# Sums of squares gathered on GpSimd, and a key projection with both weight halves side by side, in the latent stage of a two-layer trunk

## The chip, the cores and the metric

The kernel runs on one core of a Trainium2 chip, in one launch. The metric is device time in microseconds (us), and of several executions the median. Engines are named as in the profile: PE is TensorE (PEld its weight loads), DVE is VectorE, ACT is ScalarE, POOL is GpSimd, SP is SyncE, which only issues transfers here.

## The reference

The program is a trunk of two layers over 1024 latent tokens and 256 context tokens, model width 1024, in float32. The first layer (convolution and mLSTM) is not touched. The second is latent attention; what the change concerns is its input projection and its two norms:

```
s_ctx = split_cols(u_ctx @ w_in, [384, 256, 64, 2048])     # q, kv, k_r, z
s_lat = split_cols(u_lat @ w_in, [384, 256, 64, 2048])
def rms_norm(x, g):
    return x * rsqrt(mean(square(x), axis=-1) + 1e-6) * g
kv  = rms_norm(kv_c, kv_norm) @ w_ukv                       # context and latent tokens
q   = rms_norm(q_c, q_norm) @ w_uq                          # latent tokens only
k_r = apply_rope(k_r, cos, sin)                             # latent tokens
y   = (attention(q, kv, k_r) * silu(z)) @ w_out
```

`q_c` has 384 columns, `kv_c` 256, `k_r` (the rotary keys, shared by all heads) 64, `z` (the gate) 2048.

## The kernel before

Products are made in float32 quality out of two halves: an operand is rounded to a high part (ScalarE, `w_high`, `u_high`) and the rest is its low part (VectorE, a subtraction, `w_low`, `u_low`). `mm3` (lines 40 to 42) then adds high x high, high x low and low x high in PSUM.

The latent stage computes the projection transposed: a weight tile of up to 128 columns is the stationary operand, the tokens stream past it in three chunks (`CHUNKS`: 0 is the 256 context tokens, 1 and 2 are 512 latent tokens each), and eight products over the model width (`KD`), times three for the halves, add up in one PSUM bank. One such unit is an op `(t, j)`: weight tile `t`, chunk `j`. Tiles 0 and 1 are kv, 2 to 4 are q, 5 is the rotary keys (64 columns wide), 6 to 21 the gate z. `L_WORK` fixes the order of ops for all engines:

```
L_WORK = [(0, 0), (1, 0), (0, 1), (1, 1), (2, 1), (0, 2), (1, 2), (2, 2)]
L_WORK += [(t, j) for t in (3, 4) for j in (1, 2)] + [(5, 0), (5, 1), (5, 2)]
L_WORK += [(t, j) for t in range(6, 6 + AH) for j in (1, 2)]
```

The first two ops are woven into the end of the stage before (its output projection, `Output`, whose last token tile is normed and transposed meanwhile). Each engine runs its own instruction list in order and waits on semaphores. Five PSUM banks (`L_RING`) turn round: op number m may start when op m - 5 has been read. Three weight slots (`L_SLOTS`) turn round: tile t is loaded by SyncE when the last op of tile t - 3 is done, then split by ScalarE (`w_high`) and VectorE (`w_low`) at the place that `next_split` gives.

The norm needs the sum of squares over the latent columns, which lie across partitions. For each of the twelve q and kv ops, ScalarE (`Latent.evacuate`) writes the squares of the bank to one of two buffers `sq` and then a plain copy to `lat_q` or `lat_kv`; TensorE (`Latent.sum_squares`, line 1700) multiplies the squares with a matrix of ones, in plain float32, which sums over partitions and adds up over tiles. It does so behind the next op. The five results (kv for three chunks, q for two) go through a logarithm and an exponential on ScalarE (`log`, `norm`), then VectorE multiplies and splits the normed latents (`norm`, lines 1897 and 1900). The kv norm stands at op (2, 2) in the lists of both engines, the q norm at (4, 2). At (5, 2) `turned` rotates the keys. Gate ops are evacuated by a tanh on ScalarE and a multiplication on VectorE, which releases the bank (`free_d`). The gate tiles reuse `lat_q` and so wait for the q norm. SyncE stores them, and loads the first four head weights behind the first of those stores, when norm and rotation are done (`HEADS_LOAD`).

Of the kernel before, what the change touches and what calls it, by code (L numbers as in the profile page):

```python
# [1246 lines left out]
def stage_out(nc, a, keep, layer, out=None, block=None, latent=None, tail=None):  # L1247
# [10 lines left out]
    with ExitStack() as ctx:  # L1258
# [214 lines left out]
        def _(pe):  # L1473
# [87 lines left out]
class Latent:  # L1561


    def __init__(self, nc, a, keep, s, at, pj, ss):
# [3 lines left out]
        self.a_free = numbered(op for op in L_WORK if self.kind_of(op) != "z")  # L1568
        SQ = [op for op in L_WORK if self.kind_of(op) in ("q", "kv")]
        self.sq_at = sq_at = numbered(SQ)  # L1570
        self.ss_bank = {("kv", 0): 0, ("kv", 1): 1, ("q", 1): 2, ("kv", 2): 0, ("q", 2): 1}
        self.sum_end = {(g, j): max(sq_at[op] for op in SQ if self.kind_of(op) == g and op[1] == j) for g, j in self.ss_bank}
        self.sums = sorted(self.ss_bank, key=lambda x: self.sum_end[x])
        self.ln_at = numbered(self.sums)
        self.group_end = {g: max(SQ, key=lambda op: sq_at[op] if self.kind_of(op) == g else 0) for g in ("q", "kv")}
        self.last_of = {t: max(self.done_at[op] for op in L_WORK if op[0] == t) for t in range(len(L_TILES))}
# [6 lines left out]
        for j, k in self.pieces:  # L1583
# [26 lines left out]
        self.set_ok, self.free_a, self.free_d = s.sem("set_ok"), s.sem("free_a"), s.sem("free_d")  # L1610
        self.u_hi_ok, self.u_ok, self.w_hi_ok, self.w_ok, self.pj_done, self.sq_ok, self.ss_done, self.ln_ok = (s.sem(n) for n in (
            "u_hi_ok", "u_ok", "w_hi_ok", "w_ok", "pj_done", "sq_ok", "ss_done", "ln_ok"))
        self.w_src = a["od_w_in"].rearrange("a (k p) n -> p (a k) n", p=P)
# [37 lines left out]
    def w_low(self, dve, t):  # L1651
        n, b = L_TILES[t][3], t % L_SLOTS
        dve.wait_ge(self.w_hi_ok, t + 1)
        self.nc.vector.tensor_tensor(self.w_lo[b][:, :, 0:n], self.w_raw[b][:, :, 0:n], f(self.w_hi[b][:, :, 0:n]), ALU.subtract).then_inc(self.w_ok, 1)

# [8 lines left out]
    def evacuate(self, act, op):  # L1664
        j, m, n = op[1], self.sq_at[op], CHUNKS[op[1]][1]
        act.wait_ge(self.pj_done, self.done_at[op])
        if m > 2:
            act.wait_ge(self.ss_done, m - 2)
        self.nc.scalar.activation(self.sq[m % 2][:, 0:n], self.bank(op)[:, 0:n], ACT.Square).then_inc(self.sq_ok, 1)
        self.nc.scalar.copy(self.lat_of(op), self.bank(op)[:, 0:n]).then_inc(self.free_a, 1)  # L1670

    def project(self, pe, op):
        t, j = op
        n, m = L_TILES[t][3], self.done_at[op]
        out = self.bank(op)[0:n, 0:CHUNKS[j][1]]
        pe.wait_ge(self.w_ok, t + 1)
        if m > L_RING:
            old = L_WORK[m - L_RING - 1]
            if self.kind_of(old) == "z":
                pe.wait_ge(self.free_d, self.zs[old])  # L1680
            else:
                pe.wait_ge(self.free_a, self.a_free[old])
        for k in range(KD):
            if op in ((0, 0), (0, 1), (0, 2)):
                pe.wait_ge(self.u_ok, self.pieces[(j, k)])
            last = mm3(self.nc, out, (self.w_hi[t % L_SLOTS][:, k, 0:n], self.w_lo[t % L_SLOTS][:, k, 0:n]),
                       (self.u_hi[(j, k)][:, :], self.u_lo[(j, k)][:, :]), k == 0, k == KD - 1)
        last.then_inc(self.pj_done, 1)

    def sum_squares(self, pe, op):  # L1690
        j, (kind, x) = op[1], L_TILES[op[0]][:2]
        n, m = CHUNKS[j][1], self.sq_at[op]
        if m == 1:
            pe.wait_ge(self.set_ok, 2)
        pe.wait_ge(self.sq_ok, m)
        if x == 0 and kind == "kv" and j == 2:
            pe.wait_ge(self.ln_ok, self.ln_at[("kv", 0)])
        if x == 0 and kind == "q" and j == 2:
            pe.wait_ge(self.ln_ok, self.ln_at[("kv", 1)])
        self.nc.tensor.matmul(self.ss[self.ss_bank[(kind, j)]][:, 0:n], self.ones[:, :], self.sq[m % 2][:, 0:n], start=x == 0,  # L1700
                              stop=x == (2 if kind == "q" else 1)).then_inc(self.ss_done, 1)

# [60 lines left out]
def stage_latent(nc, a, keep, latent, block, tail):  # L1763

    lq, lkv, kr2, rope = keep["lq"], keep["lkv"], keep["kr2"], keep["rope"]
    WORK, TILES, SLOTS = L_WORK, L_TILES, L_SLOTS
    kind_of, bank, span, zs, a_free, sq_at = latent.kind_of, latent.bank, latent.span, latent.zs, latent.a_free, latent.sq_at
    SUMS, sum_end, ss_bank, ln_at, group_end, last_of, done_at = (
        latent.sums, latent.sum_end, latent.ss_bank, latent.ln_at, latent.group_end, latent.last_of, latent.done_at)
    lat_q, lat_kv, rms_q, rms_kv, kr, eps = latent.lat_q, latent.lat_kv, latent.rms_q, latent.rms_kv, latent.kr, latent.eps  # L1770
# [4 lines left out]
    with ExitStack() as ctx:  # L1775
# [36 lines left out]
        U_PARTS = {(0, 1): (0, 1, 2, 3), (1, 1): (4, 5, 6, 7)}  # L1812
        behind_keys = WORK[done_at[group_end["kv"]]]
        next_split = {WORK[last_of[t - SLOTS] - 1]: t for t in range(SLOTS, len(TILES))}

        @block.scalar
        def _(act):
            def evacuate(op):
                t, j = op
                kind, n = kind_of(op), CHUNKS[j][1]  # L1820
                if kind in ("kr", "z"):
                    act.wait_ge(pj_done, done_at[op])
                if kind == "kr":
# [59 lines left out]
        def _(dve):  # L1883
            def evacuate(op):
                t, j = op
                if kind_of(op) == "z":
                    dve.wait_ge(z_tanh, zs[op])
                    nc.vector.scalar_tensor_tensor(zt(t, j), zt(t, j), 1.0, bank(op)[:, :], ALU.add, ALU.mult).then_inc(free_d, 1)

            def norm(g):  # L1890
# [30 lines left out]
            for op in WORK[2:]:  # L1921
# [3 lines left out]
                if op in next_split:  # L1925
                    latent.w_low(dve, next_split[op])
                if op == behind_keys:
                    norm("kv")
                if op == group_end["q"]:
                    norm("q")  # L1930
                if op == (5, 2):
# [583 lines left out]
```

## Time and profile before

| what | value |
|---|---|
| median of three executions | 2916.73 us (2914.29 to 2917.38) |
| profiled execution, its own time | 2915.16 us |
| its span, first to last instruction | 2913.4 us |
| mean granted TensorE clock | 0.994 of full speed |
| PE busy | 2861.9 us, 98% of the span |
| DVE busy | 1534.6 us, 53% |
| ACT busy | 1192.5 us, 41% |
| POOL busy | 261.1 us, 9% |

The execution that was profiled lies 1.57 us below the median. The latent stage lies between about 1505 and 1765 us of the span, the part of it that the change touches between about 1508 and 1607 us. Times of rows are microseconds from the start of the span. Matmuls overlap, so their cost is read from start to start, not from their length.

### The profile page before, as it was taken

The numbers are of one execution on the slowest core, as the hardware profiler recorded it, in microseconds if no ns is written. First come the engines' busy times: TensorE is split into PE (matmuls) and PEld (weight loads), VectorE is DVE, ScalarE is ACT, GpSimd is POOL, SyncE is SP. The second block draws the span as 40 slices with busy tenths as digits, with TensorE's granted clock in tenths as the row PEclk, the third lists the DMA queues.
The fourth block names the chain that finished last, engine by engine and source line by source line (L and its number), as shares of the span: only waits on it lengthen the run. The fifth ranks groups of instructions, "written<-read, shape, count | busy, mean of one in ns | idle before, by whom it ended". The sixth has DMA issues, their size and how long they took to land. (4 is left out here: it accounts for less than half of the span.)

```text
span 2913.4 us, 38355 instructions
## 1 busy us (share of the span) xinstructions
PE 2861.9 (98%) x15527; PEld 2455.1 (84%) x15527; DVE 1534.6 (53%) x2782; ACT 1192.5 (41%) x1991; POOL 261.1 (9%) x279
## 2 busy tenths in 40 slices
PE   7999999999999999999999999999999999999998
PEld 6888888888888888888887887888888888888787
DVE  6646543655256536554353324665656666666544
ACT  6323312332233223342244214666666666666500
POOL 5100000000000000001320001202102022020000
PEclk9999999999999999999999999999999999999999
DMA  7311131123111311163361320100000101002332
GB/s 210 96 33 46 46 112 31 46 55 112 31 46 46 114 30 46 53 212 102 109 194 42 116 94 26 34 27 30 27 26 27 38 19 34 23 27 98 123 94 79
DMA packets 221505, 200.77 MB, mean 69 GB/s; under 512 B 12085, under 2 KB 193221, under 8 KB 221330
## 3 DMA queue, kind: packets, MB, share of 16 engines
q1 hardware_dynamic: 208578, 184.91, 20.7%
q0 software_dynamic: 2352, 8.17, 0.8%
q10 hardware_dynamic: 10400, 5.24, 0.6%
q8 instruction: 124, 2.03, 0.3%
q14 instruction: 51, 0.42, 0.0%
HBM read 157.34 MB, written 40.95 MB: 68 GB/s over the span
## 5 line engine op out<-in xcount | busy, mean ns | idle before, releaser
L40 PE MATMUL e_pj<-e_u_hi,v_w_hi 128*128 128x512 f32 (+1 forms) x864 | 310.1, 359 | 1.9 <-DVE v_kk_lo L878 1.9
L40 PE MATMUL e_pj<-e_u_hi,e_w_hi 128*128 128x512 f32 (+1 forms) x864 | 308.1, 357 | 1.0 <-PEq L58 1.0
L41 PE MATMUL e_pj<-e_u_lo,v_w_hi 128*128 128x512 f32 (+1 forms) x864 | 308.3, 357 | 0.0
L42 PE MATMUL e_pj<-e_u_hi,v_w_lo 128*128 128x512 f32 (+1 forms) x864 | 308.1, 357 | 0.0
L41 PE MATMUL e_pj<-e_u_lo,e_w_hi 128*128 128x512 f32 (+1 forms) x864 | 306.0, 354 | 0.0
L42 PE MATMUL e_pj<-e_u_hi,e_w_lo 128*128 128x512 f32 (+1 forms) x864 | 305.8, 354 | 0.0
L2177 ACT CAST t_pt_hi<-t_ring 128x512 fp32r<-128x512 f32 (+1 forms) x384 | 181.6, 520 | 233.0 <-PE t_ring L2376 233.0
L2264 DVE TENSOR_TENSOR t_pt_lo<-t_ring,t_pt_hi 128x512 fp32r<-128x512 f32 (+1 forms) x384 | 216.2, 598 | 52.0 <-ACT t_pt_hi L2177 50.7
L2193 ACT ACTIVATE t_prob<-t_scores,t_bias 128x1280 f32<-128x1280 f32 x128 | 170.7, 1334 | 90.9 <-DVE t_bias L2285 90.6
L40 PEld LDWEIGHTS e_pj<-e_u_hi,v_w_hi 128*128 128x128 f32 x864 | 164.9, 191 | 24.5 <-DVE v_kk_lo L878 2.1
L42 PEld LDWEIGHTS e_pj<-e_u_hi,v_w_lo 128*128 128x128 f32 x864 | 164.6, 190 | 23.7
L41 PEld LDWEIGHTS e_pj<-e_u_lo,v_w_hi 128*128 128x128 f32 x864 | 164.8, 191 | 21.4
L42 PEld LDWEIGHTS e_pj<-e_u_hi,e_w_lo 128*128 128x128 f32 x864 | 163.1, 189 | 23.2
L40 PEld LDWEIGHTS e_pj<-e_u_hi,e_w_hi 128*128 128x128 f32 x864 | 163.2, 189 | 22.1 <-issue 1.2
L41 PEld LDWEIGHTS e_pj<-e_u_lo,e_w_hi 128*128 128x128 f32 x864 | 163.3, 189 | 20.6
L2198 ACT ACTIVATE t_prob<-t_prob,t_rec 128x1280 f32<-128x1280 f32 x128 | 177.2, 1384 | 7.4 <-DVE t_rec L2289 7.4
L2376 PEld LDWEIGHTS t_ring<-k_ident,t_prob 128*128 128x128 f32 x1280 | 147.2, 140 | 16.7
L2376 PE MATMUL t_ring<-k_ident,t_prob 128*128 128x128 f32 x1280 | 160.3, 272 | 0.0
L40 PE MATMUL t_scores<-t_kn_hi,t_qn_hi 128*128 128x512 f32 (+1 forms) x384 | 141.5, 369 | 9.0 <-ACT t_prob L2193 7.5
L41 PE MATMUL t_scores<-t_kn_lo,t_qn_hi 128*128 128x512 f32 (+1 forms) x384 | 136.7, 356 | 0.0
L2405 PE MATMUL t_scores<-l_kr_lo,t_qs 128*128 128x512 f32 (+1 forms) x384 | 136.6, 356 | 0.0
L2404 PE MATMUL t_scores<-l_kr_hi,t_qs 128*128 128x512 f32 (+1 forms) x384 | 136.5, 355 | 0.0
(461 smaller groups left out, 6650.7 us busy)
## 6 DMA issues: line engine op xcount, KB each, us to landing
e_w_raw<-in_ev_w_in SPq DMA_DIRECT2D x72, 512.0 KB, 4.7
v_mw<-in_mod_w SPq DMA_DIRECT2D x32, 512.0 KB, 4.0
l_w_raw<-in_od_w_in SPq DMA_DIRECT2D x21, 512.0 KB, 4.0
o_m_raw<-mixT SPq DMA_DIRECT2D x20, 512.0 KB, 5.4
o_w_raw<-in_ev_w_out SPq DMA_DIRECT2D x16, 512.0 KB, 10.4
zgT<-l_lat_q SPq DMA_DIRECT2D x16, 512.0 KB, 3.8
t_zg<-zgT SPq DMA_DIRECT2D x32, 256.0 KB, 2.8
ogT<-t_zg SPq DMA_DIRECT2D x32, 256.0 KB, 2.0
```

Of the source, the lines that this page charges most:

```text
L40: nc.tensor.matmul(out, whi, xhi, start=first, stop=False)
L41: nc.tensor.matmul(out, whi, xlo, start=False, stop=False)
L42: return nc.tensor.matmul(out, wlo, xhi, start=False, stop=last)
L2177: nc.scalar.copy(dst, src).then_inc(ring_hi, 1)
L2193: nc.scalar.activation(prob[x][:, :], S[:, 0:T], ACT.Exp, bias=bias[x][:, :], accum_out=total[x][:, :]).then_inc(exp_ok, 1)
L2198: nc.scalar.mul(prob[x][:, :], prob[x][:, :], rec[x][:, :]).then_inc(prob_ok, 1)
L2264: nc.vector.tensor_tensor(dst, src, hi, ALU.subtract).then_inc(ring_free, frees(op))
L2376: last = nc.tensor.transpose(ps[:, c * P:(c + 1) * P], prob[t % 2][:, (c0 + c) * P:(c0 + c + 1) * P], ident[:, :])
L2404: nc.tensor.matmul(out, qs[b][:, tok], kr2[0][:, k0:k0 + n], start=False, stop=False)
L2405: last = nc.tensor.matmul(out, qs[b][:, tok], kr2[1][:, k0:k0 + n], start=False, stop=True)
```

## The change

Three things change, all in the latent stage.

1. The squares. ScalarE only copies the q and kv banks. GpSimd, in a new list of its own (`Latent.squares`), squares the copies and adds up the squares of a group's tiles, by chunk: groups kv 0, kv 1, kv 2 (two tiles each, three instructions), q 1, q 2 (three tiles each, five instructions), in that order, 19 instructions. The two buffers `sq` take turns as a group's accumulator and the other group's scratch, so a group's second tile waits until the sum of the group before has been taken. TensorE then makes one sum for a group, five in all, at the places that `sum_behind` gives.
2. The keys. The low half of the 64 key columns of weights is put beside the high half in one tile of 128 columns. One product with the high half of the input gives high x high in rows 0 to 63 and low x high in rows 64 to 127 of the bank; a second one, 64 columns wide, adds high x low to rows 0 to 63. ScalarE copies rows 64 to 127 to a scratch place (`extra`, in `lat_kv`), VectorE adds them to rows 0 to 63 and releases the bank.
3. The order. The kv norm moves from (2, 2) to (3, 2), the q norm from (4, 2) to (5, 2), ahead of `turned`; the logarithms of kv 0 and kv 1 to (1, 1) and (2, 2).

```diff
@@ end of the stage before, TensorE
                 latent.project(pe, (1, 0))
-                latent.sum_squares(pe, (0, 0))
                 transposes(count - 1)
-                latent.sum_squares(pe, (1, 0))
@@ class Latent
+        self.sums = [("kv", 0), ("kv", 1), ("kv", 2), ("q", 1), ("q", 2)]
+        self.sum_at = self.ln_at = numbered(self.sums)
+        self.steps_before = {("kv", 0): 0, ("kv", 1): 3, ("kv", 2): 6, ("q", 1): 9, ("q", 2): 14}
+        self.sum_behind = {(1, 1): ("kv", 0), (0, 2): ("kv", 1), (3, 1): ("kv", 2), (5, 1): ("q", 1), (6, 1): ("q", 2)}
+        self.group_end = {"kv": (1, 2), "q": (4, 2)}
...
     def w_low(self, dve, t):
+        low = self.w_hi[b][:, :, n:2 * n] if L_TILES[t][0] == "kr" else self.w_lo[b][:, :, 0:n]
...
     def evacuate(self, act, op):
         act.wait_ge(self.pj_done, self.done_at[op])
-        if m > 2:
-            act.wait_ge(self.ss_done, m - 2)
-        self.nc.scalar.activation(self.sq[m % 2][:, 0:n], self.bank(op)[:, 0:n], ACT.Square).then_inc(self.sq_ok, 1)
         self.nc.scalar.copy(self.lat_of(op), self.bank(op)[:, 0:n]).then_inc(self.free_a, 1)
...
     def project(self, pe, op):
+            if L_TILES[t][0] != "kr":
+                last = mm3(self.nc, out, (w_hi[:, k, :], w_lo[:, k, :]), u, k == 0, k == KD - 1)
+                continue
+            if k:
+                self.nc.tensor.matmul(out[0:n], w_hi[:, k, 0:n], u[1], start=False, stop=False)
+            last = self.nc.tensor.matmul(out, w_hi[:, k, :], u[0], start=k == 0, stop=k == KD - 1)
+            if k == 0:
+                self.nc.tensor.matmul(out[0:n], w_hi[:, k, 0:n], u[1], start=False, stop=False)
...
+    def squares(self, pool, group):
+        g, (kind, j) = self.sum_at[group] - 1, group
+        n, tiles, step = CHUNKS[j][1], range(2) if kind == "kv" else range(2, 5), self.steps_before[group]
+        acc, part = self.sq[g % 2][:, 0:n], self.sq[1 - g % 2][:, 0:n]
+        for x, t in enumerate(tiles):
+            lat = self.lat_of((t, j))
+            pool.wait_ge(self.free_a, self.a_free[(t, j)])
+            if step:
+                pool.wait_ge(self.sq_step, step)
+            if x == 0:
+                pool.tensor_tensor(acc, lat, lat, ALU.mult).then_inc(self.sq_step, 1)
+                step += 1
+                continue
+            if x == 1 and g:
+                pool.wait_ge(self.ss_done, g)
+            pool.tensor_tensor(part, lat, lat, ALU.mult).then_inc(self.sq_step, 1)
+            pool.wait_ge(self.sq_step, step + 1)
+            pool.tensor_tensor(acc, acc, part, ALU.add).then_inc(self.sq_step, 1)
+            step += 2
@@ stage_latent
+        extra = [lat_kv[0:DR, 0, LAT:T], lat_kv[0:DR, 0, 0:512], lat_kv[0:DR, 1, 0:512]]
+        LOGS, NORMS = {(1, 1): ("kv", 0), (2, 2): ("kv", 1)}, {(3, 2): "kv", (5, 2): "q"}
...
                 if kind == "kr":
-                    nc.scalar.copy(kr[:, span(j)], bank(op)[0:DR, 0:n]).then_inc(free_a, 1)
+                    act.wait_ge(n_lo_ok, 2)
+                    nc.scalar.copy(extra[j], bank(op)[DR:2 * DR, 0:n]).then_inc(kr_part, 1)
...
-                if op == behind_keys:
-                    norm("kv")
-                if op == group_end["q"]:
-                    norm("q")
+                if op in NORMS:
+                    norm(NORMS[op])
@@ VectorE
+                elif kind_of(op) == "kr":
+                    dve.wait_ge(kr_part, j + 1)
+                    nc.vector.tensor_tensor(kr[:, span(j)], bank(op)[0:DR, 0:CHUNKS[j][1]], extra[j], ALU.add).then_inc(free_a, 1)
@@ TensorE
-            for m, op in enumerate(WORK[2:]):
+            for op in WORK[2:]:
                 latent.project(pe, op)
-                if m and WORK[m + 1] in sq_at:
-                    latent.sum_squares(pe, WORK[m + 1])
+                if op in latent.sum_behind:
+                    latent.sum_squares(pe, latent.sum_behind[op])
+        @block.gpsimd
+        def _(pool):
+            for group in SUMS:
+                latent.squares(pool, group)
```

## Rows read from the trace of the kernel before

**Rows 1.** The page's busy times, and its group of weight loads.

```profile
PE 2861.9 (98%) x15527; PEld 2455.1 (84%) x15527; DVE 1534.6 (53%) x2782; ACT 1192.5 (41%) x1991; POOL 261.1 (9%) x279
...
L40 PEld LDWEIGHTS e_pj<-e_u_hi,v_w_hi 128*128 128x128 f32 x864 | 164.9, 191 | 24.5 <-DVE v_kk_lo L878 2.1
```

**Rows 2.** TensorE's timeline, latent stage: start us, us, engine, line, operation, tiles.

```profile
1517.87 0.39 PE L40 MATMUL e_z<-l_u_hi,l_w_hi 128*128 128x512 f32 x1
...
1523.76 0.80 PE L40 MATMUL e_pj<-l_u_hi,l_w_hi 128*128 128x512 f32 x1
...
1530.11 0.80 PE L40 MATMUL e_pj<-l_u_hi,l_w_hi 128*128 128x512 f32 x1
...
1561.39 1.02 PE L1700 MATMUL e_e<-l_sq,l_ones 128*128 128x512 f32 x2
...
1574.54 0.68 PE L40 MATMUL e_z<-l_u_hi,l_w_hi 128*64 128x256 f32 x1
...
1575.17 0.28 PE L42 MATMUL e_z<-l_u_hi,l_w_lo 128*64 128x256 f32 x1
...
1577.68 1.02 PE L1700 MATMUL e_x<-l_sq,l_ones 128*128 128x512 f32 x2
...
1589.57 0.40 PE L40 MATMUL e_pj<-l_u_hi,l_w_hi 128*128 128x512 f32 x1
...
1600.47 0.39 PE L40 MATMUL e_z<-l_u_hi,l_w_hi 128*128 128x512 f32 x1
```

**Rows 3.** TensorE's timeline, product k = 6 of op (0, 1).

```profile
1516.39 0.50 PE L40 MATMUL e_z<-l_u_hi,l_w_hi 128*128 128x512 f32 x1
```

**Rows 4.** VectorE's subtractions for the input's low halves: count, ns min/median/max.

```profile
L1662 DVE TENSOR_TENSOR l_u_lo<-l_u_raw,l_u_hi x8: 680/693/2884, 1510.1 to 1525.5; 128x512 fp32r<-128x512 f32 x8
```

**Rows 5.** GpSimd's timeline, end of the stage before, and attention.

```profile
1510.22 2.76 POOL L1369 TENSOR_TENSOR o_h_out<-o_y,o_ln_g 128x1024 f32<-128x1024 f32 x1 [0.93 <-DVE o_y L1441]
...
1516.09 0.62 POOL L1373 DMA_DIRECT2D h<-o_h_out  x1 [0.30 <-POOL o_h_out L1371]
...
1792.58 1.30 POOL L2147 TENSOR_TENSOR t_turn<-t_turn,l_rope 128x512 f32<-128x512 f32 x1
```

**Rows 6.** Transfers issued from 1514 to 1524: count, size, median us to landing.

```profile
h<-o_h_out POOLq DMA_DIRECT2D x1, 512.0 KB, 3.8
```

**Rows 7.** ScalarE's timeline: an early table load, then the latent stage.

```profile
104.39 1.28 ACT L761 ACT_TABLE_LOAD   x1
111.60 1.27 ACT L761 ACTIVATE e_gate_f<-e_gate_f 36x1280 f32<-36x1280 f32 x1 [5.93 <-DVE v_mst L842]
...
1552.28 0.68 ACT L1840 ACTIVATE l_rms_kv<-e_pj,l_eps 128x512 f32<-128x512 f32 x1
...
1559.87 0.59 ACT L1669 ACTIVATE l_sq<-e_z 128x512 f32<-128x512 f32 x1
...
1565.57 1.06 ACT L1649 CAST l_w_hi<-l_w_raw 128x1024 fp32r<-128x1024 f32 x1 [2.91 <-DMA l_w_raw<-in_od_w_in]
...
1580.69 0.69 ACT L1840 ACTIVATE l_rms_q<-e_e,l_eps 128x512 f32<-128x512 f32 x1
...
1593.48 1.05 ACT L1649 CAST l_w_hi<-l_w_raw 128x1024 fp32r<-128x1024 f32 x1 [3.06 <-DMA l_w_raw<-in_od_w_in]
...
1617.10 1.05 ACT L1649 CAST l_w_hi<-l_w_raw 128x1024 fp32r<-128x1024 f32 x1 [4.95 <-DMA l_w_raw<-in_od_w_in]
```

**Rows 8.** VectorE's timeline, latent stage.

```profile
1558.58 2.91 DVE L1900 TENSOR_TENSOR l_lkv_lo<-l_lat_kv,l_lkv_hi 128x1280 fp32r<-128x1280 f32 x2
...
1588.02 3.49 DVE L1900 TENSOR_TENSOR l_lq_lo<-l_lat_q,l_lq_hi 128x1024 fp32r<-128x1024 f32 x3
...
1595.71 1.21 DVE L1908 TENSOR_TENSOR l_lat_kv<-l_kr,l_rope 64x1024 f32<-64x1024 f32 x1
...
1606.27 0.69 DVE L1888 SCALAR_TENSOR_TENSOR l_lat_q<-l_lat_q,e_pj 128x512 f32<-128x512 f32 x1
```

**Rows 9.** GpSimd's groups of instructions, early stage: busy us, mean ns.

```profile
L194 POOL TENSOR_TENSOR e_u_lo<-m_u_raw,e_u_hi 128x512 fp32r<-128x512 f32 x8 | 22.1, 2762 | 31.2 <-DVE m_u_raw L280 31.2
```

More of the change, by code:

```diff
@@ L1568, in __init__ @@
         self.a_free = numbered(op for op in L_WORK if self.kind_of(op) != "z")
-        SQ = [op for op in L_WORK if self.kind_of(op) in ("q", "kv")]
-        self.sq_at = sq_at = numbered(SQ)
+        self.sums = [("kv", 0), ("kv", 1), ("kv", 2), ("q", 1), ("q", 2)]
+        self.sum_at = self.ln_at = numbered(self.sums)
         self.ss_bank = {("kv", 0): 0, ("kv", 1): 1, ("q", 1): 2, ("kv", 2): 0, ("q", 2): 1}
[L1572 to L1575, printed above, removed]
+        self.steps_before = {("kv", 0): 0, ("kv", 1): 3, ("kv", 2): 6, ("q", 1): 9, ("q", 2): 14}
+        self.sum_behind = {(1, 1): ("kv", 0), (0, 2): ("kv", 1), (3, 1): ("kv", 2), (5, 1): ("q", 1), (6, 1): ("q", 2)}
+        self.group_end = {"kv": (1, 2), "q": (4, 2)}
         self.last_of = {t: max(self.done_at[op] for op in L_WORK if op[0] == t) for t in range(len(L_TILES))}
@@ L1610, in __init__ @@
         self.set_ok, self.free_a, self.free_d = s.sem("set_ok"), s.sem("free_a"), s.sem("free_d")
-        self.u_hi_ok, self.u_ok, self.w_hi_ok, self.w_ok, self.pj_done, self.sq_ok, self.ss_done, self.ln_ok = (s.sem(n) for n in (
-            "u_hi_ok", "u_ok", "w_hi_ok", "w_ok", "pj_done", "sq_ok", "ss_done", "ln_ok"))
+        self.u_hi_ok, self.u_ok, self.w_hi_ok, self.w_ok, self.pj_done, self.sq_step, self.ss_done, self.ln_ok = (s.sem(n) for n in (
+            "u_hi_ok", "u_ok", "w_hi_ok", "w_ok", "pj_done", "sq_step", "ss_done", "ln_ok"))
         self.w_src = a["od_w_in"].rearrange("a (k p) n -> p (a k) n", p=P)
@@ L1653, in w_low @@
         dve.wait_ge(self.w_hi_ok, t + 1)
-        self.nc.vector.tensor_tensor(self.w_lo[b][:, :, 0:n], self.w_raw[b][:, :, 0:n], f(self.w_hi[b][:, :, 0:n]), ALU.subtract).then_inc(self.w_ok, 1)
+        low = self.w_hi[b][:, :, n:2 * n] if L_TILES[t][0] == "kr" else self.w_lo[b][:, :, 0:n]
+        self.nc.vector.tensor_tensor(low, self.w_raw[b][:, :, 0:n], f(self.w_hi[b][:, :, 0:n]), ALU.subtract).then_inc(self.w_ok, 1)
     def u_high(self, act, j, k):
@@ L1674, in project @@
         n, m = L_TILES[t][3], self.done_at[op]
-        out = self.bank(op)[0:n, 0:CHUNKS[j][1]]
+        out = self.bank(op)[:, 0:CHUNKS[j][1]]
         pe.wait_ge(self.w_ok, t + 1)
@@ L1685, in project @@
                 pe.wait_ge(self.u_ok, self.pieces[(j, k)])
-            last = mm3(self.nc, out, (self.w_hi[t % L_SLOTS][:, k, 0:n], self.w_lo[t % L_SLOTS][:, k, 0:n]),
-                       (self.u_hi[(j, k)][:, :], self.u_lo[(j, k)][:, :]), k == 0, k == KD - 1)
-        last.then_inc(self.pj_done, 1)
[L1690 to L1693, printed above, removed]
+            u, w_hi, w_lo = (self.u_hi[(j, k)][:, :], self.u_lo[(j, k)][:, :]), self.w_hi[t % L_SLOTS], self.w_lo[t % L_SLOTS]
@@ L1694, in sum_squares @@
+    def sum_squares(self, pe, group):
+        g, (kind, j) = self.sum_at[group], group
+        n = CHUNKS[j][1]
+        if g == 1:
             pe.wait_ge(self.set_ok, 2)
-        pe.wait_ge(self.sq_ok, m)
-        if x == 0 and kind == "kv" and j == 2:
+        pe.wait_ge(self.sq_step, self.steps_before[group] + (3 if kind == "kv" else 5))
+        if group == ("kv", 2):
             pe.wait_ge(self.ln_ok, self.ln_at[("kv", 0)])
-        if x == 0 and kind == "q" and j == 2:
+        if group == ("q", 2):
@@ L1699, in sum_squares @@
             pe.wait_ge(self.ln_ok, self.ln_at[("kv", 1)])
-        self.nc.tensor.matmul(self.ss[self.ss_bank[(kind, j)]][:, 0:n], self.ones[:, :], self.sq[m % 2][:, 0:n], start=x == 0,
-                              stop=x == (2 if kind == "q" else 1)).then_inc(self.ss_done, 1)
+        self.nc.tensor.matmul(self.ss[self.ss_bank[group]][:, 0:n], self.ones[:, :], self.sq[(g - 1) % 2][:, 0:n], start=True,
+                              stop=True).then_inc(self.ss_done, 1)
 class HeadWeights:
@@ L1766, in stage_latent @@
     WORK, TILES, SLOTS = L_WORK, L_TILES, L_SLOTS
-    kind_of, bank, span, zs, a_free, sq_at = latent.kind_of, latent.bank, latent.span, latent.zs, latent.a_free, latent.sq_at
-    SUMS, sum_end, ss_bank, ln_at, group_end, last_of, done_at = (
-        latent.sums, latent.sum_end, latent.ss_bank, latent.ln_at, latent.group_end, latent.last_of, latent.done_at)
+    kind_of, bank, span, zs, a_free = latent.kind_of, latent.bank, latent.span, latent.zs, latent.a_free
+    SUMS, sum_at, ss_bank, ln_at, group_end, last_of, done_at = (
+        latent.sums, latent.sum_at, latent.ss_bank, latent.ln_at, latent.group_end, latent.last_of, latent.done_at)
     lat_q, lat_kv, rms_q, rms_kv, kr, eps = latent.lat_q, latent.lat_kv, latent.rms_q, latent.rms_kv, latent.kr, latent.eps
@@ L1832, in evacuate @@
                     latent.evacuate(act, op)
-                    if op == (1, 1):
-                        log("kv", 1)
+                if op in LOGS:
+                    log(*LOGS[op])
             def log(g, j):
@@ L1838, in log @@
                 dst = rms_q[:, t0 - CTX:t0 - CTX + n] if g == "q" else rms_kv[:, t0:t0 + n]
-                act.wait_ge(ss_done, sum_end[(g, j)])
+                act.wait_ge(ss_done, sum_at[(g, j)])
                 nc.scalar.activation(dst, ss[ss_bank[(g, j)]][:, 0:n], ACT.Ln, scale=1.0 / (QR if g == "q" else KVR), bias=eps[:, :]).then_inc(ln_ok, 1)
@@ L1926, in _ @@
                     latent.w_low(dve, next_split[op])
[L1927 to L1930, printed above, removed]
+                if op in NORMS:
+                    norm(NORMS[op])
                 if op == (5, 2):
```

6 lines of the change are left out of this document (2 added, 4 removed).

## The prediction

> **What bounds the kernel now.** I read the page first: TensorE is busy for 98% of the span [rows 1], so what counts is time on TensorE's own queue, and any other engine only through a wait that ends last there. Then I read TensorE's timeline across the changed stretch, and see in it a plain cadence and two kinds of interruption [rows 2]. The cadence: from the first product of tile op (6,1) at 1589.57 to that of (7,1) at 1600.47 are two ops of 24 products, 5.45 us each, 0.227 us a product. The interruption: ops that have a sum of squares behind them start 1523.76 and 1530.11, 6.35 us apart, so a sum costs 0.90 us. Of that 0.41 sits on the next product, which stands with 0.80 us where one takes 0.39. A reader should see that a sum's own time, 0.49, is little more than half of its price.
>
> Check over the whole stretch, from (1,1) at 1517.87 to (6,1) at 1589.57, 71.70 us: eleven ops of 5.45 are 59.95, the narrow key op takes 2.74 (1574.54 to 1577.68 less 0.40 that its first product stands longer, 0.68 against 0.28), and 9.01 is left for ten sums, 0.90 each. No wait is in it: TensorE sets the pace here, VectorE, ScalarE and GpSimd are covered.
>
> Last I read ScalarE's and VectorE's timelines, since the change puts the query norm behind the last key op, and GpSimd's, since it gets the squares.
>
> **Part 1, the sums.** Twelve sums become five. Two of the removed ones (the context chunk's) stand ahead of 1517.87. They gain nothing: op (0,1), behind them, ends its wait for VectorE's last low halves of the input at 1516.39 [rows 3], and VectorE gets these no sooner, as its four subtractions start behind the layer norm, not behind the sums, and some stand 2.88 us instead of 0.69 [rows 4] beside a GpSimd instruction of 2.76 [rows 5]. TensorE arrives earlier and waits longer; if it did not, at most 2 x 0.90 = 1.8 us more would be won (bounds 0 and 1.8, I take 0). Of the other ten, five stay: 5 x 0.90 = 4.50 us. The five that stay are costed at 0.90 each, also the 256-column one.
>
> **Part 2, the keys.** Three products become two: 24 to 16 in each of three ops. By their own pitch a third of 2.74 + 2 x 5.45 = 13.64 is 4.55 us. That the two products have the pitch of the three is not shown by a row, since they alternate between 64 and 128 columns; for that see the first rival. ScalarE's copy and VectorE's addition that the keys now need are behind the product, and their bank is wanted five ops later: nothing, as long as they are done within the 5.45 us of an op each.
>
> Gain on TensorE's queue: 4.50 + 4.55 = 9.05 us. Now what is late.
>
> **Part 3, the squares on GpSimd.** A 128x512 product of two SBUF operands took 1.30 us there [rows 5]. The first group (256 columns) can start when the last store of the stage before has landed, which GpSimd waits for: issued 1516.09 [rows 5], 3.8 us [rows 6], 1519.9. Three instructions by half of 1.30 end at 1521.9, at the full price at 1523.8; TensorE asks at 1523.31. So 0 to 0.5 us; I take 0, because width sets the price of the wide ones. The second and third group have an op or more of 5.45 us between their last copy and their sum, against two instructions, 2.6 us: hidden.
>
> The fourth group (first query chunk) is the tight one. Count from A, the end of (3,2), where a sum starts at 1561.39 [rows 2]. Tile 6, which is loaded then, was cast from 1565.57 for 1.06 us [rows 7]: A+5.24. The change puts the key norm right behind this cast, on ScalarE ahead of the copy of (4,1). It took from 1552.28 to 1559.87, 7.59 us [rows 7], so the copy starts at A+12.8 and ends 0.58 us later, A+13.4. GpSimd then squares and adds, 2 x 1.30 and two handovers of 0.05: A+16.1. TensorE reaches the sum behind (5,1) at A + 2 x 5.45 + 1.83 + 3.63 = A+16.4. In time by 0.3, if nothing disturbs GpSimd. But VectorE's second subtraction for the key norm runs then: from the same start of the norm it ends at 1558.58 + 2.91 = 1561.49 [rows 8], 9.21 us on, A+14.4. Where such a subtraction met a running GpSimd instruction it stood until after that one's end [rows 4, 5]; here it is there first, so I let GpSimd wait: A+14.4 + 2.7 = A+17.1, TensorE late by 0.7 us (bounds 0 and 0.7; I take 0.7). The Trainium skill (SBUF — State Buffer, Who interferes with whom) says that a VectorE instruction with two SBUF inputs and a GpSimd one that reads SBUF shut each other out, whoever starts first keeping the port for its whole length. The trace agrees with its 2.88 us; by the rule the loss is 0.7 us, by the nearest price of a disturbed GpSimd instruction (2.76 us for 1024 columns in rows 5, against twice 1.30) it would be nothing.
>
> The fifth group starts its second tile only when the fourth sum has given its buffer back: four instructions, 5.4 us, against the 0.41 behind that sum and ops of 3.63 and 5.45. Hidden by 4 us.
>
> **Part 4, the query norm moved.** Now it stands behind op (5,2), on ScalarE and VectorE, ahead of the first gate op (6,1) and of the rotation of the keys. Count from T, the start of (6,1) (1589.57 before). With five banks, TensorE can run until (8,2), which wants the bank of (6,1): T + 5.45 + 0.90 for the last sum + 4 x 5.45 = T+28.15. The chain against it: the cast of tile 8 waits for its load, 1593.48 to 1594.53 [rows 7], T+4.96; the table load for the logarithm follows at once, 1.28 us, as a table load went ahead of its activation's wait in rows 7 (104.39, the activation at 111.60): T+6.25. The last sum is there at T+6.0. From the first logarithm at 1580.69 to the last low half at 1588.02 + 3.49 = 1591.51 [rows 7, 8] the norm takes 10.82: T+17.07. From the rotation's first product at 1595.71 to the release of the first gate bank at 1606.27 + 0.69 [rows 8] it takes 11.25: T+28.3. TensorE is late by 0.2, with a slow first product 0.3 us. If the table load is not ahead, 1.1 more; if the cast comes as late as that of tile 10, about 1.6 more. So 0 to 1.9; I take 0.3.
>
> Queued behind it: SyncE stores the first gate tile when it is released and only then loads head weights and tile 10. Before, tile 10's cast came at 1617.10 [rows 7], 10.1 us after (6,1) was released; now at T+38.4, with cast and subtraction (1.05 + 1.23) done at T+40.7, wanted at T + 28.5 + 3 x 5.45 = T+44.8. Hidden by 4 us.
>
> **Sum.** 9.05 - 0.7 - 0.3 = 8.05 us. The profiled execution took 2915.16 us (span 2913.4, the rest lies around it): 2907.1. The median is 1.57 us above that execution, so as a median I forecast 2908.7 us, 0.28% faster. A measurement of this kernel can tell about 0.2%, 5.8 us, from no change: the bound lies at 2910.9.
>
> **Rivals.**
>
> *Alternating widths cost.* In a key op the 16 products change 14 times between 64 and 128 columns, 42 times in all. If the engine had to finish one width before the next starts, a product would stand its full 0.39 instead of 0.227, 0.16 us a change, 6.8 us: gain 8.05 - 6.8 = 1.2, 2915.5 us. If the weight load, 0.19 us [rows 1], came into the open as well: 0.35 x 42 = 14.8, and the kernel is 6.7 us slower, 2923.4. It turns from gain to loss at 0.19 us a change. Against it: in rows 2 the first wide product behind the narrow ones, 1589.57, stands 0.40 where others stand 0.39, and the first narrow one behind a wide sum (0.68 against 0.28) has the same extra 0.40 as a wide one (0.80 against 0.39). For it: the step from wide to narrow without a sum between them has no row. Chances 0.08 for the first price, 0.05 for the second. The Trainium skill (TensorEngine Tiling (Array Packing), Key Properties) says that a change of the tiling mode drains the engine; by that rule 2915.5 is what comes out, and the trace, at the one clean step that it has, does not agree.
>
> *GpSimd is dearer.* Early in the kernel its subtractions of 128x512 stood 2.76 us each, with VectorE at work [rows 9]. At that price the first sum is late by 0.8, the fourth by 14.4 + 5.6 - 16.4 = 3.6, the fifth by 1.8; the release of the first gate bank then shifts less than TensorE does. Gain 9.05 - 6.2 = 2.8 us, 2913.9. For it: both engines do work on SBUF in this stretch. Against: the gaps in VectorE's timeline are long, and the undisturbed price is 1.30. Chance 0.14.
>
> *The waits are hidden, or the first two sums pay.* Then 9.05 to 10.9 us, 2907.7 down to 2905.9. Chance 0.10.
>
> *The moved norm is dearer than shown*, by more than 2 us, so that the gain falls below 0.2%: 0.03.
>
> **How the numbers follow.** The forecast's own case has 0.60: 2907 to 2910.5, with the single executions' spread about the median (2914.29 to 2917.38). Faster by over 0.2%: that case but its edge, and the case without waits, 0.66. Slower by over 0.2%: the dearest widths and a little, 0.06. Within 0.2%: dear GpSimd, drained widths, the edge, 0.28. The range from 2905 to 2914 takes in the case without waits below and dear GpSimd above; left out are the widths and the rest of the tails, under 0.2.
>
> **What will show it.** In the changed kernel: five sums in TensorE's timeline with 0.90 us each; key ops of 3.63 us (1.83 the narrow one) with a pitch of 0.227; squares of 1.30 us on GpSimd, the fourth group's first starting at the end of a VectorE subtraction; TensorE idle for about 0.7 us at the fourth sum and 0.3 us at (8,2); from (1,1) to (6,1) about 62.5 us instead of 71.7. A pitch over 0.25 in the key ops, or idle time of several us at (8,2) or a sum, would make it wrong.

## The result, and the profile after

| | before | changed |
|---|---|---|
| first comparison, median of six executions each | 2915.51 us (2913.0 to 2918.94) | 2904.51 us (2901.46 to 2907.14) |
| ratio, 95% interval | | 0.9963 (0.9951 to 0.9975) |
| second and third comparison, ratio | | 0.9963 (0.9949 to 0.9977), 0.9967 (0.9954 to 0.9979) |
| profiled execution, its span | 2913.4 us | 2904.6 us |
| latent stage in three traces each, first latent product to first product of attention | 262.7, 262.8, 262.6 us | 254.7, 254.3, 254.1 us |

The change makes the kernel faster by 0.25 to 0.49%, clear of no change. The forecast was 2908.7 us with a range down to 2905.0, and the median lies 0.5 us below that range. The way was right, the size was not: 8.05 us were forecast, the mean of all 16 timed executions of the changed kernel (2905.25) lies 10.7 us below that of the 55 of the kernel before (2915.92), with two standard errors of 1.2. The stage itself shows 8.3 us of it.

The other 2.3 us go with TensorE's granted clock. Its mean is on record for 49 of the executions before and for all 16 of the changed kernel, and the time follows it (mean us, and number of executions):

| mean granted clock, as a share of full speed | before | changed | difference |
|---|---|---|---|
| 0.992 | 2919.2 (5) | | |
| 0.993 | 2917.0 (18) | 2908.4 (2) | 8.6 |
| 0.994 | 2915.1 (20) | 2906.3 (5) | 8.9 |
| 0.995 | 2912.8 (6) | 2904.5 (7) | 8.2 |
| 0.996 | | 2902.0 (2) | |

At one clock the kernels lie 8.2 to 8.9 us apart, which is about what the stage shows, and 0.001 of clock goes with about 2 us. One line for each kernel, of equal slope, fitted to all 65 gives 8.6 us, with two standard errors of 0.7. The executions of the changed kernel had 0.9946 on average, those before 0.9936. Whether the change brings the higher clock about or chance does is not shown. Inside the stage the granted clock is 1.00 in all six traces, so the clock differs outside it.

TensorE is as busy as before, 98% of the span, with 11.2 us less of busy time in this pair of traces [rows 1] (8.3 and 7.9 less in the other two traces of the changed kernel, which had a lower clock). The page's busy times of the changed kernel:

```profile
PE 2850.7 (98%) x15489; PEld 2448.3 (84%) x15489; DVE 1537.0 (53%) x2785; ACT 1185.2 (41%) x1979; POOL 282.6 (10%) x298
```

TensorE's timeline of the changed kernel, in the order of the text below (start us, us, engine, line, operation, tiles):

```profile
1514.64 0.50 PE L40 MATMUL e_z<-l_u_hi,l_w_hi 128*128 128x512 f32 x1 [0.99 <-DVE l_u_lo L1660]
...
1521.58 0.59 PE L1723 MATMUL e_pj<-l_sq,l_ones 128*128 128x256 f32 x2
1521.82 0.59 PE L40 MATMUL e_pj<-l_u_hi,l_w_hi 128*128 128x512 f32 x1
1522.25 0.40 PE L41 MATMUL e_pj<-l_u_lo,l_w_hi 128*128 128x512 f32 x1
...
1533.40 0.80 PE L40 MATMUL e_y<-l_u_hi,l_w_hi 128*128 128x512 f32 x1
...
1572.48 0.39 PE L1686 MATMUL e_z<-l_u_lo,l_w_hi 128*64 128x512 f32 x1
1572.71 0.39 PE L1687 MATMUL e_z<-l_u_hi,l_w_hi 128*128 128x512 f32 x1
1573.12 1.12 PE L1723 MATMUL e_e<-l_sq,l_ones 128*128 128x512 f32 x2
1573.68 0.79 PE L1687 MATMUL e_pj<-l_u_hi,l_w_hi 128*128 128x512 f32 x1
1574.31 0.39 PE L1689 MATMUL e_pj<-l_u_lo,l_w_hi 128*64 128x512 f32 x1
...
1577.77 0.39 PE L40 MATMUL e_pj<-l_u_hi,l_w_hi 128*128 128x512 f32 x1
...
1606.43 0.47 PE L40 MATMUL e_pj<-l_u_hi,l_w_hi 128*128 128x512 f32 x1 [0.38 <-DVE l_lat_q L1910]
```

From above: the wait for VectorE's low halves in op (0,1), which was a trifle before [rows 3], is now 0.99 us, so the first two sums gave TensorE nothing. The narrow sum costs from 1521.58 to 1522.25 less one product of 0.23, 0.44 us: 0.24 until the next product starts, and 0.20 more than usual on that one. A wide sum still leaves 0.80 us on the next product, as in [rows 2], which is 0.41 more than usual. In the key ops narrow and wide products follow each other at 0.23 us. The fourth sum starts at 1573.12, 0.41 us behind the product before it instead of 0.23: a wait of 0.18 us, and 0.11 more until the next product (0.56 instead of 0.45). From (1,1), which starts at 1516.14, to (6,1) at 1577.77 are 61.63 us, where 71.70 were [rows 2] and 62.5 were forecast. The last row is op (8,2), held for its bank.

GpSimd's timeline of the changed kernel:

```profile
1514.33 0.62 POOL L1373 DMA_DIRECT2D h<-o_h_out  x1 [0.30 <-POOL o_h_out L1371]
1517.67 0.60 POOL L1703 TENSOR_TENSOR l_sq<-l_lat_kv 128x256 f32<-128x256 f32 x1 [2.72 <-DMA h<-o_h_out]
...
1519.11 0.73 POOL L1710 TENSOR_TENSOR l_sq<-l_sq,l_sq 128x256 f32<-128x256 f32 x1
...
1552.48 1.29 POOL L1710 TENSOR_TENSOR l_sq<-l_sq,l_sq 128x512 f32<-128x512 f32 x1
1569.82 1.87 POOL L1708 TENSOR_TENSOR l_sq<-l_lat_q 128x512 f32<-128x512 f32 x1 [16.05 <-ACT l_lat_q L1665]
1571.77 1.30 POOL L1710 TENSOR_TENSOR l_sq<-l_sq,l_sq 128x512 f32<-128x512 f32 x1
1573.21 1.84 POOL L1703 TENSOR_TENSOR l_sq<-l_lat_q 128x512 f32<-128x512 f32 x1
...
1577.73 1.04 POOL L1708 TENSOR_TENSOR l_sq<-l_lat_q 128x512 f32<-128x512 f32 x1
1578.85 1.28 POOL L1710 TENSOR_TENSOR l_sq<-l_sq,l_sq 128x512 f32<-128x512 f32 x1
```

And VectorE's, ScalarE's for the two chains that were moved:

```profile
1567.88 2.92 DVE L1925 TENSOR_TENSOR l_lkv_lo<-l_lat_kv,l_lkv_hi 128x1280 fp32r<-128x1280 f32 x2
1572.61 1.54 DVE L1652 TENSOR_TENSOR l_w_lo<-l_w_raw,l_w_hi 128x1024 fp32r<-128x1024 f32 x1 [1.81 <-ACT l_w_hi L1646]
...
1605.60 0.69 DVE L1910 SCALAR_TENSOR_TENSOR l_lat_q<-l_lat_q,e_pj 128x512 f32<-128x512 f32 x1
```

```profile
1569.17 0.57 ACT L1665 COPY l_lat_q<-e_pj 128x512 f32<-128x512 f32 x1
...
1581.94 1.05 ACT L1646 CAST l_w_hi<-l_w_raw 128x1024 fp32r<-128x1024 f32 x1 [3.38 <-DMA l_w_raw<-in_od_w_in]
1583.01 1.28 ACT L1865 ACT_TABLE_LOAD   x1
1584.30 0.69 ACT L1865 ACTIVATE l_rms_q<-e_e,l_eps 128x512 f32<-128x512 f32 x1
```

What to see: a square of 512 columns takes GpSimd 1.04 us, an addition 1.29. Two squares stand longer. The first, 1.87 us, starts at 1569.82, while VectorE's second subtraction for the key norm runs until 1570.80, and ends 0.89 us after that. The second, 1.84 us, starts at 1573.21, while VectorE splits a weight tile until 1574.15, and ends 0.90 us after that.

### The profile page after: what moved, and what is told of

Same layout as the page of the kernel before. It is cut to its first block and busy times, and to the rows that moved or that the text cites. A ratio compares the mean times of both kernels' runs of the same rounds, so it can differ in the third digit from the quotient of the medians.

```text
span 2904.6 us, 38293 instructions
## 1 busy us (share of the span) xinstructions
PE 2850.7 (98%) x15489; PEld 2448.3 (84%) x15489; DVE 1537.0 (53%) x2785; ACT 1185.2 (41%) x1979; POOL 282.6 (10%) x298
## 5 line engine op out<-in xcount | busy, mean ns | idle before, releaser
L652 POOL TENSOR_TENSOR v_wgt<-v_wgt,v_mask 128x128 f32<-128x128 f32 x80 | 40.3, 507 | 1063.6 <-DMA v_wgt<-r_rows 1063.3
```

The costliest lines, as they stand in the source:

```text
L652: pool.tensor_tensor(wgt[d][x][:, :], wgt[d][x][:, :], mask[:, d, :], ALU.add).then_inc(masked, 1)
```

## The experiments

A ratio is always that of a kernel to the kernel before on the same chip. "Stage" is the time from the first latent product to the first product of attention in the trace, "outside" the rest of the span. Eleven more runs followed, of eight kernels in all, the two of the change among them; the table has what the traces say, the sections what each run was for. A row without a ratio is a kernel that was executed once.

| kernel | first latent product at | stage | outside | ratio (95%) |
|---|---|---|---|---|
| before | 1504.69 | 262.68 | 2650.7 | |
| before, second trace | 1504.74 | 262.78 | 2650.6 | |
| before, timed against itself | 1501.44 | 262.56 | 2650.6 | 1.0001 (0.9992 to 1.0010) |
| changed | 1502.46 | 254.66 | 2649.9 | 0.9963 (0.9951 to 0.9975) |
| changed, second | 1504.42 | 254.27 | 2652.2 | 0.9963 (0.9949 to 0.9977) |
| changed, third | 1506.17 | 254.06 | 2651.8 | 0.9967 (0.9954 to 0.9979) |
| sums only | 1505.74 | 258.60 | 2654.0 | 0.9989 (0.9980 to 0.9998) |
| keys only | 1502.26 | 258.27 | 2651.2 | 0.9980 (0.9971 to 0.9989) |
| two spare sums | 1505.11 | 254.57 | 2649.9 | |
| squares twice | 1505.59 | 257.47 | 2651.0 | |
| two moves | 1503.82 | 253.00 | 2649.8 | |
| two moves, timed | 1504.38 | 253.35 | 2649.7 | 0.9962 (0.9948 to 0.9976) |
| rounded sums, moved | 1502.06 | 250.61 | 2646.6 | 0.9958 (0.9945 to 0.9970) |

**The changed kernel again, twice, and the kernel before against itself.** No edit.

> The changed kernel once more, unaltered. Theory 'eight': the change is worth what the latent stage of its trace shows, 8.0 us from the first latent product to the first product of attention; the rest of the 11.0 us between the medians is spread between executions. Expects a ratio of 0.9966 to 0.9977 (6.7 to 10 us) and, in the trace, again about 254.7 us from the first latent product to attention, whatever the time before the stage. Theory 'eleven': some 2.5 us are won outside the stage; expects 0.9962 or less (11 us or more) and a stretch before the stage that is shorter by 2 us again (first latent product at about 1502.5 us).

> The changed kernel a third time, for more timed executions and a third trace. If the 2.6 us by which its executions so far lie below what the latent stage explains (10.9 against 8.3 us) are chance: ratio 0.9967 to 0.9976 this time (7 to 9.5 us). If they belong to the change: 0.9959 to 0.9966 (10 to 12 us), stage again 254.3 to 254.7 us, and a part outside the stage that is 2 to 3 us shorter than in the kernel before.

> The kernel before, unaltered, for a second trace of it. If the spread between executions lies outside the latent stage: the stage takes 262.7 us again (within 0.5) and the time before it, or behind it, differs by up to 2 us from the first trace. If the stage itself varies by some us, the 8.0 us read from one pair of traces are not worth much.

> The kernel before against itself. If groups of executions of one program agree as well as their interval says: ratio within 0.9995 to 1.0005. If a program's executions in one place can be off by 2 to 3 us against the same program's elsewhere: outside 0.9993 to 1.0007, and then 2.6 us unexplained mean nothing.

The stage repeats within 0.2 us before and within 0.6 us changed, so its 8.3 us (262.67 less 254.33, means of three) stand. The first latent product, ahead of which no instruction was changed, moves by 4.7 us between executions, so the profiled span of one pair says little. The granted clock of the stretch ahead of it is 1.00 in the two traces where it comes first (1501.44 and 1502.46) and 0.99 in the other four. The three comparisons of the changed kernel gave 10.8, 10.8 and 9.6 us, between the two expectations; the kernel before against itself gave 1.0001, which is 0.3 us, with an interval that still lets in 2 us either way. Of the 10.7 us, 2.3 are in no part of these traces: outside the stage the three traces of the changed kernel (mean 2651.3) are no shorter than those before (2650.6). These six executions had nearly the same mean clock, 0.994 three times before and 0.995, 0.994 and 0.993 changed, so a difference in clock does not show in them; the 2.3 us are those that go with the clock in the table of the section before. Why the timed executions of the changed kernel had a higher clock stays open.

**Sums only, keys only.** The edit of the first is the change without its key part, of the second the key part alone, here its products:

```diff
-            last = mm3(self.nc, out, (self.w_hi[t % L_SLOTS][:, k, 0:n], self.w_lo[t % L_SLOTS][:, k, 0:n]),
-                       (self.u_hi[(j, k)][:, :], self.u_lo[(j, k)][:, :]), k == 0, k == KD - 1)
...
+            if k:
+                self.nc.tensor.matmul(out[0:n], w_hi[:, k, 0:n], u[1], start=False, stop=False)
+            last = self.nc.tensor.matmul(out, w_hi[:, k, :], u[0], start=k == 0, stop=k == KD - 1)
+            if k == 0:
+                self.nc.tensor.matmul(out[0:n], w_hi[:, k, 0:n], u[1], start=False, stop=False)
```

> The changed kernel with the keys as before (three products, plain copy). Forecast's sizes: five sums of 0.90 us less, 4.5 us, and 0.5 us more as the narrow sum costs 0.44; the wait for the fourth sum goes, since the keys are longer, the one at op (8,2) stays at 0.5: 4.5 us faster (ratio 0.9985). If GpSimd's squares held TensorE up by more than the trace shows: 3 us or less.

> The kernel before with the keys of the change alone (squares, sums and norms stay). Forecast's sizes: 24 products less at their own pitch, 4.6 us faster (ratio 0.9984), no new wait. Rival (alternating widths cost): under 2 us, with a pitch over 0.25 us in the key ops of the trace. Together with sums only about 9.0 us, of which the whole change then loses about 0.5 us at the fourth sum.

Stage 4.1 us shorter with the sums alone (4.5 expected), 4.4 with the keys alone (4.6 expected); 8.5 together, 8.3 for the whole. As times, 0.9989 and 0.9980, 3.2 and 5.8 us, each interval holding what was expected. The second is more than its stage shows, and again its executions had the higher mean clock, 0.9945 against 0.9936 of the first. TensorE's timeline of keys only, with the narrow op's end, an old sum, and the first wide key op, shows that alternating 64 and 128 columns costs nothing that can be seen (0.11 to 0.12 us from start to start at 256 columns, 0.23 at 512):

```profile
1574.28 0.28 PE L1692 MATMUL e_z<-l_u_lo,l_w_hi 128*64 128x256 f32 x1
1574.39 0.28 PE L1693 MATMUL e_z<-l_u_hi,l_w_hi 128*128 128x256 f32 x1
1574.51 1.02 PE L1708 MATMUL e_x<-l_sq,l_ones 128*128 128x512 f32 x2
...
1575.60 0.39 PE L1695 MATMUL e_z<-l_u_lo,l_w_hi 128*64 128x512 f32 x1
1575.83 0.40 PE L1692 MATMUL e_z<-l_u_lo,l_w_hi 128*64 128x512 f32 x1
1576.06 0.40 PE L1693 MATMUL e_z<-l_u_hi,l_w_hi 128*128 128x512 f32 x1
1576.29 0.40 PE L1692 MATMUL e_z<-l_u_lo,l_w_hi 128*64 128x512 f32 x1
```

**Two spare sums.** The first two sums are put back where they were, over the latents themselves, their result unused:

```diff
+                latent.spare_sum(pe, (0, 0))
                 transposes(count - 1)
+                latent.spare_sum(pe, (1, 0))
...
+        pe.wait_ge(self.free_a, self.a_free[op])
+        self.nc.tensor.matmul(self.ss[0][:, 0:256], self.ones[:, :], self.lat_of(op), start=True, stop=True)
```

> The changed kernel with two sums of the old kind (256 columns, of the latents themselves, result unused) put back where the first two were, ahead of op (0,1). Forecast: they cost nothing, the wait at the seventh product of (0,1) shrinks from 0.95 us to about 0.1, stage unchanged within 0.2 us (254.2 to 254.7). Rival: they cost their own 0.8 us.

Stage 254.57 us, within the changed kernel's 254.1 to 254.7: they cost nothing. TensorE's wait in op (0,1) shrinks to 0.36 us:

```profile
1517.23 0.50 PE L40 MATMUL e_z<-l_u_hi,l_w_hi 128*128 128x512 f32 x1 [0.36 <-DVE l_u_lo L1662]
```

**Squares twice.** Every square is made a second time, with a wait on the first:

```diff
+            self.spare += 1
+            pool.tensor_tensor(part, lat, lat, ALU.mult).then_inc(self.twice, 1)
+            pool.wait_ge(self.twice, self.spare)
             pool.tensor_tensor(part, lat, lat, ALU.mult).then_inc(self.sq_step, 1)
```

> The changed kernel with every square made twice in a row by GpSimd (12 instructions more, 1.04 us each for 512 columns). If only the waits named in the forecast hold TensorE: the fourth sum is later by 1.1 us, the fifth loses its slack of 3.1 us and waits about 0.3, the first three stay hidden; stage 1.2 to 1.5 us longer than in the changed kernel (255.6 to 256.1 us). If GpSimd's work in itself slows the stage (through VectorE's port): several us more, with TensorE waiting for VectorE's low halves.

Missed: the stage is 3.1 us longer, not 1.2 to 1.5, though only the fourth sum waits. It is not the other reading either: TensorE's wait for VectorE's low halves in op (0,1) is 0.45 us here and 0.99 in the changed kernel. GpSimd's addition for the fourth sum stood 2.12 us instead of 1.29; VectorE's split of tile 7, which began at 1574.94, ran until 1576.34, and the addition ends 1.12 us after that. GpSimd's and VectorE's rows of this kernel:

```profile
1574.22 1.04 POOL L1715 TENSOR_TENSOR l_sq<-l_lat_q 128x512 f32<-128x512 f32 x1
1575.34 2.12 POOL L1717 TENSOR_TENSOR l_sq<-l_sq,l_sq 128x512 f32<-128x512 f32 x1
```

```profile
1574.94 1.40 DVE L1653 TENSOR_TENSOR l_w_lo<-l_w_raw,l_w_hi 128x1024 fp32r<-128x1024 f32 x1 [1.70 <-ACT l_w_hi L1647]
```

So TensorE stood idle for 2.07 us, and after that its granted clock fell. TensorE's timeline, and the busy times by stretch (length, busy time of PE, PEld, DVE, ACT, POOL, then the granted clock):

```profile
1577.52 1.95 PE L1730 MATMUL e_e<-l_sq,l_ones 128*128 128x512 f32 x2 [2.07 <-POOL l_sq L1717]
...
1579.69 0.63 PE L1690 MATMUL e_pj<-l_u_lo,l_w_hi 128*64 128x512 f32 x1
1580.12 0.63 PE L1687 MATMUL e_pj<-l_u_lo,l_w_hi 128*64 128x512 f32 x1
1580.55 0.63 PE L1688 MATMUL e_pj<-l_u_hi,l_w_hi 128*128 128x512 f32 x1
```

```profile
1570.00:1574.00 4.00, 4.00 (x27) 3.25 (x25) 3.25 (x3) 2.63 (x5) 1.73 (x1) 1.00 0.51 131
1574.00:1578.00 4.00, 1.93 (x8) 1.13 (x7) 2.33 (x3) 1.86 (x3) 3.70 (x4) 0.96 0.00 0
1578.00:1582.00 4.00, 4.00 (x11) 2.07 (x10) 0.00 (x0) 0.00 (x0) 3.71 (x4) 0.61 0.02 4
1582.00:1586.00 4.00, 4.00 (x19) 3.13 (x18) 0.68 (x1) 0.59 (x1) 3.62 (x5) 1.00 0.16 37
```

Products follow at 0.43 us instead of 0.23, the lower clock level (1.2 GHz): a clock of 0.61 over 4 us makes 1.56 us lost on top of the wait, by estimate from these rows. The two add to 3.6 us, of which 0.1 to 0.3 are lost at this sum in the changed kernel too: a little more than the 3.1 that the stage shows.

**Two moves.** The key norm goes behind (4,1), so that ScalarE copies that op first, and the rotation behind (6,2), so that the first gate banks are released first; the second edit is made on both engines:

```diff
-... {(3, 2): "kv", (5, 2): "q"}
+... {(4, 1): "kv", (5, 2): "q"}
...
-                if op == (5, 2):
+                if op == (6, 2):
                     turned()
```

> The changed kernel with the key norm behind (4,1) instead of (3,2) and the rotation behind (6,2) instead of (5,2), sums as they are. If the places of the norms make the two waits (0.1 to 0.45 us at the fourth sum, 0.5 us at op (8,2)): both gone, stage 0.6 to 1.0 us shorter, 253.4 to 253.9 us. If something else makes them (GpSimd's speed, the load of tile 8): they stay.

> The changed kernel with the key norm behind (4,1) and the rotation behind (6,2), now timed. By its stage (253.0 us against 262.7) 9.7 us faster than before, ratio 0.9967. If the changed kernel's extra 2.6 us belong to what this kernel shares with it (squares on GpSimd, keys side by side): 12.3 us, ratio 0.9958.

Both waits are gone and the stage is 253.0 and 253.35 us, 0.7 to 1.7 us shorter than in any trace of the changed kernel; as a time, 0.9962, not told apart from it. GpSimd now squares (4,1) ten microseconds ahead of its sum, and the fourth sum follows its product by 0.23 us. GpSimd's, then TensorE's timeline:

```profile
1563.43 1.19 POOL L1708 TENSOR_TENSOR l_sq<-l_lat_q 128x512 f32<-128x512 f32 x1 [9.05 <-ACT l_lat_q L1665]
```

```profile
1573.32 0.39 PE L1687 MATMUL e_z<-l_u_hi,l_w_hi 128*128 128x512 f32 x1
1573.55 1.02 PE L1723 MATMUL e_e<-l_sq,l_ones 128*128 128x512 f32 x2
1574.00 0.80 PE L1687 MATMUL e_pj<-l_u_hi,l_w_hi 128*128 128x512 f32 x1
```

**Rounded sums, with the two moves.** The summed squares are written in the rounded format of the other products, as are the ones:

```diff
-        self.ones = sb("ones", [P, P], at["ones"])
+        self.ones = sb("ones", [P, P], at["ones"], F32R)
...
+            out = self.sq_r[g % 2][:, 0:n] if x == len(tiles) - 1 else acc
-            pool.tensor_tensor(acc, acc, part, ALU.add).then_inc(self.sq_step, 1)
+            pool.tensor_tensor(out, acc, part, ALU.add).then_inc(self.sq_step, 1)
```

> The changed kernel with three edits: the summed squares are rounded to the format of the other products (one pass instead of two on TensorE), the key norm stands behind op (4,1) and the rotation behind (6,2). If a sum's price is that of plain float32 (two passes and the slow product behind it), a sum falls from 0.90 to 0.23 us, 3 us less for five; the two waits go, 1.0 us less: 4 us faster than the changed kernel, ratio 0.9957 to 0.996 to before. If the slow product behind a sum comes from changing the stationary operand, a sum keeps 0.64 us and the whole is 2 us faster than the changed kernel. If the waits at the fourth sum and at (8,2) have another cause than the place of the two norms, they are seen in its trace still.

The stage is 250.6 us, 3.7 shorter than the changed kernel's mean and 12.1 shorter than before; the time is 0.9958 of before, the lowest ratio of all, though its interval overlaps that of the changed kernel. A sum is now one product among others, 0.23 us, and the next one stands 0.40 instead of 0.80. So the price of a sum was that of its plain float32, not of changing the stationary operand. The kernel gives up part of the precision of these sums for it; what that does to the result is not shown. TensorE's timeline:

```profile
1570.49 0.39 PE L1688 MATMUL e_z<-l_u_hi,l_w_hi 128*128 128x512 f32 x1
1570.72 0.39 PE L1725 MATMUL e_e<-l_sq_r,l_ones 128*128 128x512 f32 x1
1570.95 0.40 PE L1688 MATMUL e_pj<-l_u_hi,l_w_hi 128*128 128x512 f32 x1
```

## Why the prediction was right or wrong

**What bounds it.** Right: the stage is TensorE's queue plus the waits that end last on it. In the first pair of traces 10.07 us are won from (1,1) to (6,1), 0.50 lost ahead of it and 1.55 behind it, the fifth sum and the wait at (8,2): 8.02 us, as the stage shows.

**Part 1, the sums.** Right that the first two give nothing: the wait behind them grew to 0.99 us, and spare sums in their place cost nothing. Right at 0.90 us for the wide ones. Mis-sized: the 256-column sum that stays, costed at 0.90, costs 0.44 us. I had no row for the product behind a narrow sum and took the wide price without a lower bound. What a sum adds to the next product goes by the sum's width: 0.40 behind a wide one, on a narrow product as on a wide one [rows 2], and 0.20 behind the narrow one.

**Part 2, the keys.** Right: 4.4 us alone, 4.55 forecast.

**Part 3, the squares.** The mechanism of the fourth sum was right step by step: ScalarE's copy of (4,1) at A+12.7 (12.8 forecast; A is 1556.51, the start of (4,1), one op of 5.44 us before the next at 1561.95), VectorE's subtraction to A+14.3 (14.4), TensorE's arrival at A+16.4 (16.4). GpSimd waited for VectorE, 1.87 us for a square of 1.04. The Trainium skill (SBUF — State Buffer, Who interferes with whom) has the one that comes second wait for the whole instruction of the other, and the trace agrees but for 0.15 us: the square stands for 0.98 us until the subtraction ends and 0.89 beyond, where a whole one takes 1.04. The size was off: the forecast took the price of a product of two tiles, 1.30 us, where 0.89 were left. So TensorE lost 0.1 to 0.3 us at the fourth sum in the three traces, not 0.7. With the copy moved ahead, the wait is gone.

**Part 4, the query norm moved.** The chain was right: table load ahead of the wait, first logarithm at T+6.5 (6.25 forecast), release of the first bank at T+28.5 (28.3). The loss is 0.45 to 0.7 us in the three traces, 0.3 forecast; with the rotation moved it is gone.

**The sum.** For the stage 8.05 us were forecast, 8.3 measured: +0.46 for the narrow sum and about +0.45 at the fourth, -0.3 at (8,2), the rest in op (0,1) and in the traces' spread; that these errors largely cancel is luck. The step that failed is the last one, from the trace to the median and its range. "The median is 1.57 us above that execution, so as a median I forecast 2908.7" carries one base over and puts at nothing, without a reason, that the changed kernel's executions may have another granted clock than those before. The forecast lies 3.4 us above the mean of the changed kernel, 2905.25. Of these, 0.8 are the base, a median of three (2916.73) where the mean of 55 is 2915.92; 0.3 are the stage; and 2.3 go with a mean clock of 0.9946 instead of 0.9936, of which the table's 2 us for 0.001 explain about 2.1. The low end of 2905 let in only the waits inside the stage and the first two sums, and nothing for the clock. That the first comparison lies outside the range is in part chance: its executions had the highest mean clock of the three comparisons, 0.9948, and the medians of the second and third, 2905.75 and 2905.38, lie inside it. What makes the clock of the changed kernel's executions higher is not shown.

**The rivals.** Alternating widths: refuted, by the pitch of 0.23 us in the key ops and by keys only. The Trainium skill (TensorEngine Tiling (Array Packing), Key Properties) has the engine drain on a change of tiling mode; here, at 42 changes between 64 and 128 columns, 0.23 us from start to start where a whole product stands 0.39, the trace shows no drain. GpSimd dearer: refuted, 1.04 us for a square and 1.29 for an addition, not 2.76. That it would have mattered is shown by squares twice, and by more than its own time. Waits hidden or the first two sums paying (down to 2905.9): refuted, the waits are there and the two sums pay nothing. The slower case did not come near.

## What to carry to other kernels

A plain float32 product among rounded ones costs here about four times a rounded one of its width (0.90 us against 0.227 at 512 columns, 0.44 against 0.11 to 0.12 at 256), and about half of that shows only on the product behind it. Count it from start to start of its neighbours, and price each width by itself. When work moves to an idle engine, its slack is set by the last input that reaches it, here a copy queued behind another norm on ScalarE and a subtraction on VectorE, and not by its share of busy time; moving that input ahead took the wait away. A time that rests on one trace needs the spread of the executions in its range, and executions are best compared at the same mean granted clock.

## What the runs showed of the hardware that was not expected

A product of a tile with itself on GpSimd takes 1.04 us for 512 columns (0.60 for 256), one of two tiles 1.30 [rows 5], an addition of two 1.29 (0.73 for 256).

The time of an execution goes with its mean granted TensorE clock, about 2 us for 0.001: 2919.2 us at 0.992 and 2912.8 at 0.995 in the kernel before.

An idle time of 2.07 us on TensorE was followed by a granted clock of 0.61 over 4 us, after 1.00 ahead of it, with products at 0.43 us. The wait of 0.99 us in the changed kernel was followed by products at 0.23 us, the higher level (2.4 GHz).
